# A decoder layer on eight cores: the distances of the prompt attention added by TensorE instead of VectorE

### What is the reference?

```python
def _sink_attend(q, k, v, dist, valid, sinks):
    s = jnp.einsum('...qhgd,...khd->...hgqk', q, k).astype(jnp.float32) * (HEAD_DIM ** -0.5)
    s = s - _alibi_slopes()[:, :, None, None] * dist[..., None, None, :, :]
    s = jnp.where(valid[..., None, None, :, :], s, NEG_INF)
    sink = sinks.astype(jnp.float32)[:, :, None, None]
    m = jnp.maximum(jnp.max(s, axis=-1, keepdims=True), sink)
    p = jnp.exp(s - m)
    p = p / (jnp.sum(p, axis=-1, keepdims=True) + jnp.exp(sink - m))
    return jnp.einsum('...hgqk,...khd->...qhgd', p.astype(v.dtype), v)
```

### What does the change do?

The table of distances is kept in bf16 and loaded by the other DMA queue. For each half of the scores, TensorE first multiplies the identity by the table (512 columns, the table read twice), and the two score matmuls of that half accumulate onto it. VectorE's add and the copy of the scores in SBUF go; the maximum and the exponentials read PSUM. The scores' banks are held until the exponentials are done. In the list of a step the scores stand last, where they stood ahead of the segments.

```diff
@@ order_conv
-        if k < len(att):
-            out.append(("S",) + att[k])
         if 1 <= k <= len(att):
             out.append(("E",) + att[k - 1])
...
             out.append(("PV", qb, hk))
+        if k < len(att):
+            out.append(("S",) + att[k])
@@ build
-        base = sb("base_sb", [128, 256], F32)
+        base = sb("base_sb", [128, 256], BF16)
@@ TensorE, scores
+                if ci == 0 and qb == 0 and hk == 0:
+                    e.wait_ge(S["d_base"], 16)
...
-                for hh in (0, 1, 2, 3):
-                    half, chunk = hh % 2, 2 * hk + hh // 2
-                    ins = e.matmul(ps[:, half, (hh // 2) * 256:(hh // 2) * 256 + nk], lhsT=AR[half * 64:(half + 1) * 64, chunk, qs:qs + 128],
-                                   rhs=kT[half * 64:(half + 1) * 64, hk, k0:k0 + nk], start=True, stop=True)
+                for half in range(2):
+                    e.matmul(ps[:, half, 0:2 * nk], lhsT=ident_b[:], rhs=base[:, 256 - nk:256].unsqueeze(1).to_broadcast([128, 2, nk]),
+                             start=True, stop=False)
+                    for hi in range(2):
+                        ins = e.matmul(ps[:, half, hi * nk:(hi + 1) * nk], lhsT=AR[half * 64:(half + 1) * 64, 2 * hk + hi, qs:qs + 128],
+                                       rhs=kT[half * 64:(half + 1) * 64, hk, k0:k0 + nk], start=False, stop=(hi == 1))
                 ins.then_inc(S["pe_S"], tick("pe_S", ci, qb, hk))
-                held[0] = held[1] = [("dve_S", (ci, qb, hk))]
+                held[0] = held[1] = [("act_P", (ci, qb, hk))]
@@ ScalarE, softmax
+                nk = len(kbs) * 128
                 for hh in range(4):
-                    lo, hi = hh * 256 + kbs[0] * 128, hh * 256 + 256
-                    ins = e.activation(out=P[sl][:, lo:hi], in_=nlog[sl][:, lo:hi], func=AF.Exp, scale=SLOPE[4 * hk + hh], bias=mneg[sl][:, hh:hh + 1])
+                    ins = e.activation(out=P[sl][:, (hh + 1) * 256 - nk:(hh + 1) * 256], in_=ps[:, hh % 2, (hh // 2) * nk:(hh // 2 + 1) * nk],
+                                       func=AF.Exp, scale=SLOPE[4 * hk + hh], bias=mneg[sl][:, hh:hh + 1])
@@ VectorE, softmax
-                e.tensor_tensor(out=biased, in0=scored, in1=base[:, off:256].unsqueeze(1).unsqueeze(1).to_broadcast([128, 2, 2, nk]),
-                                op=ALU.add).then_inc(S["dve_S"], tick("dve_S", ci, qb, hk))
-                e.wait_ge(S["dve_S"], at("dve_S", ci, qb, hk))
-                e.tensor_reduce(out=mneg[sl][:], in_=nlog[sl][:, :].rearrange("p (h k) -> p h k", k=256)[:, :, off:256], op=ALU.max,
+                nk = len(kbs) * 128
+                e.tensor_reduce(out=mneg[sl][:].rearrange("p (a b) -> p a b", b=2),
+                                in_=ps[:, 0:2, 0:2 * nk].rearrange("p b (a k) -> p a b k", k=nk), op=ALU.max,
                                 axis=AX.X).then_inc(S["dve_mx4"], tick("dve_mx4", ci, qb, hk, 0))
@@ GpSimd and SyncE: the load
+                if key == ("wv", 0):
+                    e.dma_start(out=base[:], in_=base_d).then_inc(S["d_base"], 16)
...
-            e.dma_start(out=base[:], in_=base_d).then_inc(S["d_base"], 16)
```

More of the change, by code:

```diff
@@ L254 @@
          "act_sg", "act_fe", "act_ft", "act_fst", "act_ge", "act_sX", "act_ses", "act_sT", "act_so",
-         "dve_set", "dve_mod", "dve_hT", "dve_hs", "dve_qk", "dve_v", "dve_S", "dve_mx4", "dve_m", "dve_t4", "dve_sl", "dve_den", "dve_rc", "dve_o", "dve_u", "dve_cst",
+         "dve_set", "dve_mod", "dve_hT", "dve_hs", "dve_qk", "dve_v", "dve_mx4", "dve_m", "dve_t4", "dve_sl", "dve_den", "dve_rc", "dve_o", "dve_u", "dve_cst",
          "dve_cv", "dve_t", "dve_mg", "dve_mt", "dve_mx", "dve_fh", "dve_fc2", "dve_fc3", "dve_fg",
@@ L378, in build @@
         sink16, nslope16 = sinks[:, 0:16], sinks[:, 16:32]
-        nlog = xl
         PTs = xn
@@ L1331, in softmax @@
                 sl = hk % 2
-                if ci == 0 and qb == 0 and hk == 0:
-                    e.wait_ge(S["d_base"], 16)
                 if hk >= 2 or qb > 0:
```

### What did one profiled run look like?

How to read it: one execution, slowest core, us unless ns; L and a number is a source line. 1 busy time by engine, 2 the same in 40 slices (tenths; PEclk the granted TensorE clock), 3 DMA queues, 4 the chain that set the end, 5 groups by cost and what they waited for, 6 DMA issues and landing times.

```text
span 1465.3 us, 28333 instructions; the slowest of 8 cores (1450.5 to 1465.3 us)
## 1 busy us (share of the span) xinstructions
PE 1271.5 (87%) x8997; PEld 724.3 (49%) x8997; DVE 783.3 (53%) x1719; ACT 657.3 (45%) x1489; POOL 89.4 (6%) x169
## 2 busy tenths in 40 slices
PE   0596889899799999988899889999969889979897
PEld 0363555455366545554555445554545555534443
DVE  1236874225466535688622646654548843546645
ACT  2524654114545554476611554453326641355532
POOL 0000000000110000000000001000100000011000
PEclk9998999999899999999999999999989899989999
DMA  9757354863499566831465355456994148456564
GB/s 188 125 108 123 70 105 91 140 115 59 89 156 153 88 144 158 187 66 23 88 114 92 71 97 99 77 91 139 165 215 76 33 75 149 88 97 107 95 113 119
DMA packets 39471, 160.85 MB, mean 110 GB/s; under 512 B 8928, under 2 KB 12128, under 8 KB 31200
## 3 DMA queue, kind: packets, MB, share of 16 engines
q0 software_dynamic: 29648, 127.97, 52.0%
q1 hardware_dynamic: 9680, 31.07, 6.4%
HBM read 277.03 MB, written 13.89 MB: 199 GB/s over the span
## 4 chain that ended last, share of the span: by engine, by line
PE 40%; DVE 24%; issue 13%; ACT 12%; DMA 9%; DVEq 2%; ACTq 1%; SPq 0%; POOL 0%; POOLq 0%
PE ps L451 29%; PE ps L814 7%; DVE B_sb L1498 5%; DVE C_sb L1493 5%; ACT ge L1085 4%; DVE xl L1344 4%; DVE mneg L1347 4%; DMA ring<-wmg_t 3%; DMA arena<-ckT 2%; ACT xn L865 2%; ACT hT L887 2%; DMA x<-xin 2%; DMA xl<-xin 1%; PE ps L556 1%; PE ps L461 1%
## 5 line engine op out<-in xcount | busy, mean ns | idle before, releaser
L451 PE MATMUL ps<-hT,ring 128*128 128x512 bf16 (+2 forms) x4544 | 761.1, 325 | 55.2 <-ACT hT L887 17.3
L451 PEld LDWEIGHTS ps<-hT,ring 128*128 128x128 bf16 x4544 | 414.5, 99 | 377.2 <-issue 120.0
L814 PE MATMUL ps<-ring,arena 128*128 128x512 bf16 x748 | 165.7, 381 | 2.0 <-DMA ring<-wdn_t 0.9
L1085 ACT ACTIVATE ge<-B_sb 128x512 bf16<-128x512 bf16 (+2 forms) x132 | 66.7, 505 | 174.8 <-DVE B_sb L1498 174.7
L1450 DVE TENSOR_TENSOR C_sb<-ps,sg 128x512 bf16<-128x512 f32 (+2 forms) x96 | 51.4, 536 | 173.7 <-PE ps L451 171.6
L1050 ACT ACTIVATE sg<-ps 128x512 bf16<-128x512 f32 (+2 forms) x96 | 45.0, 472 | 196.8 <-PE ps L451 143.4
L1505 DVE TENSOR_TENSOR arena<-ps,ge 128x512 bf16<-128x512 f32 (+2 forms) x132 | 70.7, 535 | 103.5 <-ACT ge L1085 102.6
L451 PE MATMUL ps<-arena,ring 128*128 128x512 bf16 (+2 forms) x768 | 125.8, 317 | 0.0
L814 PEld LDWEIGHTS ps<-ring,arena 128*128 128x128 bf16 x748 | 72.8, 98 | 88.8 <-issue 5.5
L978 ACT ACTIVATE sg<-xl,mneg 128x256 bf16<-128x256 f32 (+1 forms) x256 | 106.9, 490 | 13.6 <-DVE mneg L1353 13.5
L451 PEld LDWEIGHTS ps<-arena,ring 128*128 128x128 bf16 x768 | 70.1, 98 | 48.2
(11 more groups left out here) (140 smaller groups left out, 1102.9 us busy)
## 6 DMA issues: line engine op xcount, KB each, us to landing
ring<-wup_t POOLq DMA_DIRECT2D x66, 512.0 KB, 6.6
ring<-wmg_t POOLq DMA_DIRECT2D x24, 1024.0 KB, 8.9
ring<-wcv_t POOLq DMA_DIRECT2D x24, 768.0 KB, 9.1
ring<-wdn_t POOLq DMA_DIRECT2D x12, 1024.0 KB, 9.2
x<-xin SPq DMA_DIRECT2D x17, 512.0 KB, 24.6
y<-x SPq DMA_DIRECT2D x17, 512.0 KB, 6.4
ring<-wadaT_t POOLq DMA_DIRECT2D x8, 1024.0 KB, 13.6
ring<-wq_t POOLq DMA_DIRECT2D x6, 1024.0 KB, 10.1
```

The source lines that it names most:

```text
L451: ins = e.matmul(ps[:, b, 0:n], lhsT=lhs(kc), rhs=rhs(kc), start=(kc == 0), stop=(kc == 7))
L814: ins = e.matmul(ps[:, tt, 0:512], lhsT=AR[:, jf, tt * 128:(tt + 1) * 128], rhs=wv[:, jf - a, :], start=(jf == 0), stop=(jf == NJF - 1))
L1085: e.activation(out=ge[buf][:, 0:n], in_=B_sb[buf][:, 0:n], func=AF.Gelu).then_inc(S["act_ge"], tick("act_ge", ci, jf, gi))
```

### How long did it take before?

| | |
|---|---|
| time, median of 3 runs | 1468.09 us |
| time of the profiled execution | 1466.82 us |
| span of its slowest core | 1465.3 us |
| TensorE matmuls busy | 1271.5 us, 87% of the span |
| VectorE busy | 783.3 us, 53% |
| ScalarE busy | 657.3 us, 45% |
| chain of waits, TensorE / VectorE / ScalarE | 40% / 24% / 12% |
| distances added, line 1344 | 64 times, 75.6 us |
| maximum over keys, line 1347 | 64 times, 75.9 us |
| exponentials, line 978 | 256 times, 106.9 us |

### What was expected?

VectorE was taken to hold up the interleaved stretches, with TensorE close behind; a gain of at most 17 us and about 20 us given back roughly cancel, giving 1470 us, range 1444 to 1500 us.

### Faster or slower?

Run time went up by 3.6%.

| | before | after |
|---|---|---|
| median of 4 runs | 1467.28 us | 1520.01 us |
| profiled execution, time / span of its slowest core | 1466.82 / 1465.3 us | 1519.77 / 1517.2 us |

The changed kernel takes 1.0362 times the time before (95% interval 1.0339 to 1.0386): 53 us more. Ratios are of undisturbed runs alone; some medians further down hold disturbed runs, and there the ratio is what counts.

What follows compares the result with a forecast made beforehand.

Steps and rivals of the forecast that it cites:

- TensorE's new work: In the three interleaved convolution and attention stretches, two 512-column matmuls per unit add 0.475 us, 30.4 us over 64 units.
- VectorE's relief: In the same stretches, VectorE loses the distance add, 1.21 us per unit, about 77 us; at most 17 us gained.
- The late scores: Scores behind the step's other matmuls help a unit's loop, 4.6 us with hand-overs, fit TensorE's mean step of 5.4 us.
- short steps: Some 15 to 20 steps with only a short projection, about 3 us, wait 1 to 1.5 us; about 20 us lost.
- The way to end slower: VectorE's and ScalarE's other queued work stretches the loop to 5.5 us; 0.5 us more per unit, about 1502 us.

### Why was the prediction wrong?

The change made the kernel 53 us slower (1467.28 to 1520.01 us, ratio 1.0362), and no difference was forecast: 1470 us, 1444 to 1500 us. The forecast balanced some 30 us of new work on TensorE against about as much of its idle time, which a lighter VectorE was to remove. In the three stages of the attention (362.0 us before and 406.8 us after on one core) TensorE's matmuls were busy 302.6 us before and 352.8 us after, 50 us more, and the rest of the length went from 59.4 to 54.0 us only. So the new work was some 20 us too small in the forecast, and of the idle time some 25 us that were to go stayed.

**The main cause: scores at the end of a step used up all that VectorE gained, and TensorE's scores got dearer on top.** Three measured times make the account. The old kernel with only the scores moved to the end of a step took 1574.63 us, 107 us more. With the add also taken from VectorE, the maximum and the exponentials reading PSUM, and no distances applied at all, it took 1490.73 us: 84 us came back, and the kernel was still 23 us slower than before. With the distances on TensorE, as in the change, it took 1520.01 us: another 29 us. This is one way through the steps of the change; in another order the same steps may have other prices.

**TensorE's new work, forecast as two 512-column matmuls, 0.475 us in a unit.** This term was mis-sized. From the first matmul of a unit's scores to the next other matmul 0.33 us went by before and 1.27 us after; some 0.85 us of the difference are new, and the rest is a change of form that was counted elsewhere before. The forecast counted columns only. Each change between 128-row and 64-row matmuls costs about 0.1 us, there are four in a unit where there were two, and the scores of the two halves of the rows no longer run side by side. With the distance matmuls issued together and the scores alternating behind them the stretch was 0.85 us and the kernel took 1496.23 us. With the scores over all 128 rows (other numbers, the same columns and order), so that the form never changes, it was 0.87 us and 1499.58 us. Both give back 20 to 24 us, most of the 0.4 us times 64, 26 us, that left the stretch.

**VectorE's relief, forecast as at most 17 us.** That VectorE held TensorE up before is borne out by the trace: the longest waits of the attention, 27.2 us, were for its division. What the relief alone would bring was not measured. It was to show before TensorE became the limit, and with the scores late it didn't: with TensorE's old work and the add gone the kernel was slower than before.

**The late scores, forecast as a help ("the more so as the scores now stand behind the step's other matmuls").** This is the step that failed. A loop of one unit's scores, maximum and exponentials of 4.6 us was compared with TensorE's mean step of 5.4 us, some 20 us were set aside for short steps, and the new place itself had no price. The forecast asked when the banks come free, and not what else TensorE, in order, waits for between two units' scores. In a short step the loop measured 5.24 us and went by the division: the division queues on VectorE behind the maximum, the values wait for it, and the next scores stand behind the values. TensorE's own work in that step, 3.2 us, was forecast well (about 3 us); its wait was 2.08 us and not 1 to 1.5 us. The exponentials end only 0.3 us before the next scores start, so two loops are nearly equally long. Moving the division ahead of the maximum removed its waits (36.9 to 0.6 us) and gave 45.5 us of waits for the exponentials, and the kernel got slower (1543.53 us); in one of its units the maximum came 2.41 us behind the first distance matmul, where in a unit of the change it was 1.53 us, since the division now stood ahead of it. Freeing the banks after the maximum, with exponentials of a constant table, left it as it was (ratio 1.0373). With both, and without the distance matmuls, the ratio was 1.0397, and the transposes waited for ScalarE (34.9 and 28.8 us). So it isn't one wait. What fits all of this is that the order leaves one step between a unit's scores and its transposes, and that short steps don't cover maximum and exponentials.

**The way to end slower, forecast as a loop of 5.5 us and 1502 us.** It blamed other work, in order on the queues, that stretches the loop, and this was right in kind; but it was given 14%, its loop went by the exponentials where the measured one went by the division, and it hadn't the dearer scores in it.

What stays open: the change with the scores at the old place wasn't run, so what the accumulation alone would cost or bring is not measured. That the shorter distance from scores to transposes is what the late place costs is not shown. It rests on the order measured alone and on where the waits went when one after the other was opened, and the moved division lengthened the way from scores to exponentials besides, as said above. A kernel with the scores late and the transposes a step later wasn't run.

### What carries over to other kernels?

When work moves to an engine that runs in order, count the time until its next instruction starts, with changes of matmul form and lost side-by-side running, and not the columns. When an operation is moved within a software pipeline, count how many steps lie between it and each consumer, for every engine's queue, and compare the chain with the shortest step, not the mean one. If freeing one wait only brings up the next, the name of the last wait says little: ask whether the order leaves too short a distance, and test the distance itself.

### What did the runs show of the hardware?

- Going from a 128-row matmul to 64-row ones, or back, costs TensorE about 0.1 us: 512 columns start to start take 0.31 to 0.32 us with the change and 0.21 to 0.22 us without it. Waiting weight loads show it in the trace as 0.21 to 0.24 us of idle time put down to "issue".
- Four 64-row score matmuls of 256 columns, alternating between the row halves, take 0.33 us until the next matmul starts; the same four, half after half with a distance matmul between the halves, take two pieces of 0.32 us.
- The clock was lower where TensorE had waited. In the kernel after, the stretch behind the wait of 2.08 us in the short step ran at the lower of the two clock levels (1.2 GHz, granted clock 0.50, the column behind the busy times):

```profile
695.40:698.20 2.80, 2.80 (x16) 1.10 (x14) 0.46 (x1) 0.10 (x1) 0.00 (x0) 0.50 0.96 178
```

  The distance matmul at 695.44 in that stretch took 0.58 us where the one at 690.20 took 0.38 us. In the kernel with only the order changed, the one with the longest waits, the three stages on one core had granted clocks of 0.86, 0.87 and 0.84 where they had 0.95, 0.95 and 0.91 before, and the same matmuls were busy 324.8 us where they were busy 302.6 us. So an estimated 22 of its 107 us are clock and not waiting.
